# Three up-projection chunks of every odd expert move from the weight ring into buffers of their own

## The chip, the cores and the metric

One core of a Trainium2 chip runs the whole program. The metric is the device time of one execution in microseconds (us). Five engines work side by side: TensorE (PE in the rows, with its weight loads as PEld), VectorE (DVE), ScalarE (ACT), GpSimd (POOL) and SyncE (SP), which here only issues transfers. Sixteen DMA engines move the data between HBM and the on-chip memory (SBUF).

## The reference

One encoder layer on 512 tokens and 16 meta tokens, 1024 wide, in float32: a token mixer (a gated linear recurrence and a latent attention, gated and projected back), then a mixture of experts, then a last normalisation.

```python
h = h + mixed @ w_out[l]
h = h + moe(rms_norm(h, norm_ffn[l]), w_router[l], b_router[l], w1[l], b1[l], w2[l], b2[l])
return rms_norm(h, norm_final)[:, N_META:]
# moe: the 4 best of 32 experts for each token; for an expert e and its tokens:
hid = x_pad[toks] @ w1[e] + b1[e]
glu = jnp.minimum(hid[..., :D_FF], SWIGLU_LIMIT)
lin = jnp.clip(hid[..., D_FF:], -SWIGLU_LIMIT, SWIGLU_LIMIT)
act = glu * jax.nn.sigmoid(SWIGLU_ALPHA * glu) * (lin + 1)
return (act @ w2[e] + b2[e]).astype(jnp.float32) * wts[:, None]
```

For one expert `w1[e]` is 1024 x 2048 (8 MiB) and `w2[e]` is 1024 x 1024 (4 MiB). All 32 experts are used, so 384 MiB of expert weights are read once each.

## The kernel before

The program is written by hand: each engine has its own instruction list, and semaphores order them. The first 0 to 590 us are the mixer (the front end). The router and the tables of tokens follow, and from 669 us on the 32 experts, one after the other in an order by the number of their tokens (`ids_i` holds the order, so SP reads an expert's number before it issues its loads; expert 1 below means the second in that order). The numbers of 32-row groups of tokens of the experts are 3, 3, 2, 3, 3, 2, ..., 2, 2 (`GROUPS`).

The weights live in `ring`, 12 slots of 1 MiB, which hold exactly one expert: a w1 chunk (128 of the 1024 input rows) fills one slot, eight chunks make w1; four slots hold w2 in two halves of 2 MiB. TensorE works in the order up(e), that is eight chunks of w1, then down(e - 1), the eight pieces of w2 of the expert before. When it is done with chunk k it counts `w1_used` up (for the last chunk `pe_hid`), and `w2_used` and `pe_y` in the same way for w2. SP issues all weight loads on one queue, and each waits for the release of the slots that it overwrites:

- expert 0: four loads of 2 MiB, at 590 us, into slots that the front end has left (L643); its w2 in two loads (L646), when the output projection has left its slots;
- expert 1: eight loads of 1 MiB, each when expert 0's chunk is used (L694);
- expert 2: four loads of 2 MiB (L643);
- experts 3 to 31, in a loop: `load_up`, two loads of 4 MiB, the first when the expert before is done with its chunks 0 to 3, the second when it is done with all eight (L664); `load_down`, two loads of 2 MiB (L646).

TensorE waits before chunks 0 and 4 for a half (`up`, L2501; for the first three experts more often). Ahead of an expert GpSimd gathers its tokens from `xt_dram` with three (or two) indirect transfers (L961), VectorE transposes them (L1854), and TensorE starts. Behind it GpSimd scatters the expert's output rows to `y_dram` (L987). At the very end the rows of `y_dram` come back into ring slots as planes (L722, L724) and are added up.

Two tiles of the front end are not used by the experts: `h_keep` (1 MiB; last read by the attention's products), and `uT_sb` (a little over 2 MiB), of which the router uses a part, the tables of tokens another, and the end of the program a third (`token_no`, `mine`). `gain_l`, the gain of the last normalisation, is loaded at 590 us into `at_sb`. In the front end GpSimd forms sums of gate weights (`weight_sums`, L913 to L918) that TensorE's products (L2378) wait for.

Of the kernel before, what the change touches and what calls it, by code (L numbers as in the profile page):

```python
# [13 lines left out]
P = 128  # L14
# [174 lines left out]
def build(ctx, nc, x, meta, norm_mix, w_in, m_b_i, m_b_f, m_norm, w_m_proj, a_norm_q,  # L189
# [81 lines left out]
    const_in, if_in, cq_in, rope_in = map(sem, ("const_in", "if_in", "cq_in", "rope_in"))  # L271
    x_turned_in = [sem(f"x_turned_in{n}") for n in range(3)]
    x_tile_in = [sem(f"x_tile_in{m}") for m in range(MT + 1)]
# [54 lines left out]
    ov_e, ov_b, drow_f = col(OVW), col(OVW), col(MT, TOPK)  # L328
    gT = view(uT_sb, 2 * D, P)
    tab_e = view(uT_sb, 2 * D + 256, TT, 32, 2)  # L330
    key_row, above = view(uT_sb, 2 * D + 448, E), view(uT_sb, 2 * D + 480, E)
    short, ov_short = view(uT_sb, 2 * D + 512, E), view(uT_sb, 2 * D + 544, OVW)
    key_col, rank_col = view(uT_sb, 2 * D + 568, 1), view(uT_sb, 2 * D + 569, 1)
    above_all = view(uT_sb, 0, E, E)
    zeros = view(at_sb, 2 * D, D)
# [150 lines left out]
    xtT = [view(uT_sb, n * D, KT, P) for n in range(2)]  # L486
    sq_junk = view(uT_sb, KT * T - D, D)
# [3 lines left out]
    ov_cmp, ov_tmp = view(uT_sb, 0, OVW, E), view(uT_sb, D, OVW, E)  # L491
    b2_sb = view(low_sb, 1024, D)
# [59 lines left out]
    def _(sp):  # L552
# [5 lines left out]
        def load_turned(n):  # L558
            k0, k1 = K_CHUNKS[n]
            sp.dma_start(uT_sb[:, k0 * TK:k1 * TK], x_turned[:, k0 * TK:k1 * TK]).then_inc(x_turned_in[n], 16)  # L560

# [85 lines left out]

        def load_up_pairs(i, e):

            for c in range(4):  # L650
                if c < 3:
                    sp.wait_ge(w1_used, i * (KT - 1) + (2 * c + 3 - KT))
                else:
                    sp.wait_ge(pe_hid, i)
                load_w1(c, e)

# [31 lines left out]
        load_w2(1, 0)  # L688
        for k in range(KT):
            if k < KT - 1:  # L690
                sp.wait_ge(w1_used, k + 1)
            else:
                sp.wait_ge(pe_hid, 1)
            sp.dma_start(w1_c[k].rearrange("p c n -> p (c n)"), w1v[:, 1:2, k, :].rearrange("p e n -> p (e n)")).then_inc(chunk_in[k], 16)  # L694
        sp.wait_ge(pos_used, IDS_KNOWN)
# [3 lines left out]

        load_up_pairs(2, expert_of(2))  # L700
# [362 lines left out]
    def _(act):  # L1063
# [248 lines left out]
    def _(dve):  # L1312
# [15 lines left out]
        for n, (k0, k1) in enumerate(K_CHUNKS):  # L1328
            dve.wait_ge(x_turned_in[n], 16)
            for k in range(k0, k1):  # L1330
                nc.vector.tensor_scalar(uT[:, k, :], uT[:, k, :], g_mix[:, k:k + 1], None, ALU.mult).then_inc(ut_ready, 1)
# [681 lines left out]
    def _(pe):  # L2013
# [481 lines left out]

        def up(e, n, k, g, at=0, pieces=4):
            if k % pieces == 0:
                pe.wait_ge(chunk_in[k], 16 if k % 2 else e * 16 + 16)
            for t in range(g):
                for j in range(4):  # L2500
                    last = nc.tensor.matmul(PS[32 * j:32 * j + 32, at + t, :].rearrange("p (c n) -> p c n", c=2), xgT[n][:, k, 32 * t:32 * t + 32],  # L2501
                                            w1_c[k][:, :, j * QR:(j + 1) * QR], start=k == 0, stop=k == KT - 1)
            last.then_inc(pe_hid if k == KT - 1 else w1_used, 1)
# [14 lines left out]
        def step(i, r, same_banks=True):  # L2518

            e, n = i * PERIOD + r, r % 2  # L2520
            pe.wait_ge(xgT_ready, e + 1)
            up_start(e, n, same_banks)
            for k in range(KT):
                up(e, n, k, groups_at(i, r), pieces=PIECES.get(i * PERIOD + r, 4) if isinstance(i, int) else 4)
            down(e - 1, groups_at(i, r - 1))
# [13 lines left out]
        for k in range(KT):  # L2539
            up(0, 0, k, TT, Y_BANK, PIECES[0])  # L2540
# [51 lines left out]
        with pe.If(over > 0):  # L2592
            pe.wait_ge(last_added, MT)
            with pe.Fori(0, over) as n:
# [3 lines left out]
                for k in range(KT):  # L2598
                    up(n + E, 0, k, TT)
                down(n + E, TT, landed=(n + E) * 16)  # L2600
# [22 lines left out]
```

## Time and profile before

| | us |
|---|---|
| three runs, median (lowest to highest) | 1691.28 (1689.91 to 1694.38) |
| the profiled execution | 1691.85 |
| its span | 1690.2 |
| TensorE busy in the span | 1576.7 (93%) |
| TensorE's wait for weights in up (L2501) | 62.1 |
| mean granted TensorE clock | 0.978 |

The span is what the profiler records between the first and the last instruction; some 1.6 us of the profiled execution lie around it. The page gives for 40 slices of the span how busy each engine is and what the DMA engines move; the chain that ended last is followed back from the end to whatever released each step.

### The profile page before, as it was taken

Reading aid. Unit: us, or ns where it says so; the run is one execution under the profiler, and the core shown is the slowest. Engines: PE = TensorE matmul, PEld = TensorE weight load, DVE = VectorE, ACT = ScalarE, POOL = GpSimd, SP = SyncE. Lnnn points to the kernel's source line nnn. Section 1 sums busy time; section 2 is a strip of 40 time slices with the busy share of each in tenths; the row PEclk is TensorE's granted clock in tenths of the full one; section 3 lists DMA queues with packets and bytes.
Section 4 is the critical chain, followed back from the end, with each engine's and each line's share of the span. In section 5 each row is a group of like instructions: output and inputs, shape, how many; then the busy total and the mean of one; then the engine's idle time right before and its main releaser. Section 6 shows DMA issues by size and latency. Waiting matters only on the chain.

```text
span 1690.2 us, 33518 instructions
## 1 busy us (share of the span) xinstructions
PE 1576.7 (93%) x14281; PEld 853.7 (51%) x14281; DVE 667.8 (40%) x1191; ACT 205.1 (12%) x442; POOL 419.9 (25%) x452
## 2 busy tenths in 40 slices
PE   7999999999999998999899898989899998998887
PEld 5778887677678854343333333433333333333334
DVE  5665658566565435622213221312213222313125
ACT  2211112233220011000000000100000000000001
POOL 1543235121229414121211211121211211211201
PEclk9999999999999997999999999999999999999999
DMA  7442333111144354999999999999999999999997
GB/s 264 153 138 86 126 115 94 45 50 40 50 149 104 99 238 145 372 394 428 425 422 430 422 423 412 417 420 431 420 397 428 423 427 407 419 428 405 422 428 294
DMA packets 91985, 498.21 MB, mean 295 GB/s; under 512 B 9296, under 2 KB 58688, under 8 KB 74016
## 3 DMA queue, kind: packets, MB, share of 16 engines
q1 hardware_dynamic: 78320, 463.06, 67.9%
q0 software_dynamic: 13040, 32.61, 5.6%
q8 instruction: 111, 1.82, 0.4%
q10 hardware_dynamic: 496, 0.56, 0.1%
q14 instruction: 18, 0.15, 0.0%
HBM read 477.56 MB, written 23.89 MB: 297 GB/s over the span
## 4 chain that ended last, share of the span: by engine, by line
PE 68%; DMA 26%; issue 2%; DVE 1%; POOL 1%; ACT 0%; SPq 0%; POOLq 0%; ACTq 0%; DVEq 0%
PE PS L2501 25%; DMA ring<-in_w 24%; PE PS L529 9%; PE PS L2092 8%; PE PS L2513 7%; PE PS L2378 6%; PE PS L2407 3%; PE PS L2321 2%; PE PS L2343 2%; DMA ring<-y_dram 1%; PE PS L2325 1%; PE PS L2310 1%; PE PS L2044 1%; DMA x_sb<-in_x 1%; PE PS L2588 1%
## 5 line engine op out<-in xcount | busy, mean ns | idle before, releaser
L2501 PE MATMUL PS<-ring,mix_sb 128*32 128x512 f32 x5376 | 610.0, 612 | 63.3 <-DMA ring<-in_w 62.1
L2501 PEld LDWEIGHTS PS<-ring,mix_sb 128*32 128x32 f32 x5376 | 173.3, 113 | 482.5 <-issue 391.0
L2513 PE MATMUL PS<-ring,hm_sb 128*32 128x256 f32 x5376 | 296.3, 379 | 0.8 <-DMA ring<-in_w 0.7
L1913 DVE TENSOR_TENSOR low_sb<-PS,low_sb 128x1536 f32<-128x1536 f32 (+1 forms) x32 | 49.8, 1557 | 605.8 <-PE PS L2501 605.8
L2513 PEld LDWEIGHTS PS<-ring,hm_sb 128*32 128x32 f32 x5376 | 172.3, 110 | 132.3 <-issue 19.0
L1016 POOL COPY ints<-ints 128x3 int32 (+1 forms) x30 | 5.6, 185 | 677.4 <-ACT hm_sb L1256 677.4
L1250 ACT ACTIVATE hm_sb<-hm_sb 128x768 f32<-128x768 f32 (+1 forms) x32 | 24.5, 765 | 709.0 <-DVE hm_sb L1915 709.0
L961 POOL DMA_INDIRECT mix_sb<-xt_dram,ints x84 | 86.3, 1027 | 61.4 <-POOL ints L1003 23.9
L987 POOL DMA_INDIRECT y_dram<-hm_sb,ints x80 | 80.7, 1009 | 44.4 <-POOL ints L1016 25.5
L1926 DVE STREAM_TRANSPOSE hm_sb<-mix_sb 128x768 f32<-128x768 f32 (+1 forms) x32 | 45.2, 1414 | 74.5 <-PE PS L2513 74.5
L1854 DVE STREAM_TRANSPOSE mix_sb<-mix_sb 128x768 f32<-128x768 f32 (+1 forms) x32 | 45.9, 1433 | 32.8 <-DMA mix_sb<-xt_dram,ints 32.8
L2407 PE MATMUL PS<-ring,mix_sb 128*128 128x512 f32 x128 | 56.8, 595 | 0.0
L529 PE MATMUL PS<-ring,uT_sb 128*128 128x256 f32 x256 | 56.0, 379 | 0.0
L529 PEld LDWEIGHTS PS<-ring,uT_sb 128*128 128x128 f32 x256 | 48.3, 190 | 6.6 <-issue 0.2
L529 PE MATMUL PS<-uT_sb,ring 128*128 128x280 f32 (+2 forms) x176 | 50.0, 444 | 0.0
L1256 ACT COPY hm_sb<-PS 128x768 f32<-128x768 f32 (+1 forms) x32 | 23.0, 719 | 193.6 <-PE PS L2513 193.6
L2092 PE MATMUL PS<-uT_sb,ring 128*128 128x256 f32 x192 | 44.1, 379 | 0.0
L868 POOL TENSOR_TENSOR ring<-ring 128x512 f32<-128x512 f32 x8 | 10.1, 1266 | 131.9 <-PE PS L2092 131.9
L529 PEld LDWEIGHTS PS<-uT_sb,ring 128*128 128x128 f32 x176 | 33.2, 190 | 16.3 <-issue 12.0
L2092 PEld LDWEIGHTS PS<-uT_sb,ring 128*128 128x128 f32 x192 | 35.8, 190 | 5.8 <-issue 1.4
L2092 PE MATMUL PS<-x_sb,ring 128*128 128x256 f32 x160 | 37.7, 382 | 0.0
L1921 DVE SCALAR_TENSOR_TENSOR mix_sb<-low_sb,tabs,hm_sb 128x256 f32<-128x256 f32 x84 | 36.1, 481 | 3.0
(418 smaller groups left out, 1794.9 us busy)
## 6 DMA issues: line engine op xcount, KB each, us to landing
ring<-in_w SPq DMA_DIRECT2D x58, 4096.0 KB, 20.2
ring<-in_w SPq DMA_DIRECT2D x72, 2048.0 KB, 21.4
ring<-in_w_in SPq DMA_DIRECT2D x24, 512.0 KB, 5.4
ring<-in_w_in SPq DMA_DIRECT2D x8, 1024.0 KB, 5.3
y_dram<-at_sb POOLq DMA_DIRECT2D x4, 2048.0 KB, 10.4
ring<-in_w SPq DMA_DIRECT2D x8, 1024.0 KB, 5.3
ring<-y_dram SPq DMA_DIRECT2D x3, 2048.0 KB, 22.7
x_sb<-in_x SPq DMA_DIRECT2D x8, 512.0 KB, 8.5
```

What stands on the lines that cost most here:

```text
L529: last = nc.tensor.matmul(out, w, r, start=n == 0, stop=n == len(pairs) - 1)
L961: pool.indirect_dma_start(out=xg[n][:, t, :], out_offset=None, in_=xt_dram, in_offset=bass.IndirectOffsetOnAxis(ap=idx[t], axis=0), bounds ...
L987: pool.indirect_dma_start(out=y_dram, out_offset=bass.IndirectOffsetOnAxis(ap=idx[:, t:t + 1], axis=0), in_=y_sb[n][:, t, :], in_offset=No ...
L1854: V.transpose(xgT[n].rearrange("p k (t c) -> p t k c", t=TT)[:, 0:g], xg[n].rearrange("p t (c k) -> p t k c", k=KT)[:, 0:g]).then_inc(xgT_ ...
L1913: V.tensor_tensor(hid, PS[:, at:at + g, :], b1_row.unsqueeze(1).broadcast_to([P, g, 2 * QR]), ALU.add).then_inc(hid_used, 1)
L1921: V.scalar_tensor_tensor(act_sb[:, t, :], l_sb[:, t, :], gates(t), s_sb[:, t, :], ALU.mult, ALU.mult).then_inc(act_ready, 1)
L1926: V.transpose(actT.rearrange("p k (t c) -> p t k c", t=TT)[:, 0:g], act_sb.rearrange("p t (c k) -> p t k c", k=KT)[:, 0:g]).then_inc(actT_ ...
L2092: last = nc.tensor.matmul(PS[:, b, h * TH:(h + 1) * TH], w[:, k, :], x[:, k, :], start=k == 0, stop=k == KH - 1)
L2378: last = nc.tensor.matmul(PS[:, 4 * n + b, h * TH:(h + 1) * TH], w[:, k, :], x[:, k, :], start=k == 0, stop=k == KH - 1)
L2407: last = nc.tensor.matmul(bank(2 * (m % 2) + c), mixT[:, k, m * P:(m + 1) * P], w_o[:, k, c * BANK:(c + 1) * BANK], start=k == 0, stop=k = ...
L2501: last = nc.tensor.matmul(PS[32 * j:32 * j + 32, at + t, :].rearrange("p (c n) -> p c n", c=2), xgT[n][:, k, 32 * t:32 * t + 32], w1_c[k][ ...
L2513: last = nc.tensor.matmul(PS[32 * j:32 * j + 32, Y_BANK + t, 0:QR], actT[:, k, 32 * t:32 * t + 32], w2_in[k // 2][:, k % 2, j * QR:(j + 1) ...
```

## The change

Chunks 0, 1 and 2 of the experts 1, 3, 5, ..., 29 no longer go into the ring. Chunks 0 and 1 have a place in `uT_sb`, chunk 2 has one in `h_keep` (`w1_lead`). For even experts and for expert 31 the chunks stay in the ring. The ring slots of chunks 0 to 2 are now filled for the next even expert, two experts ahead, as soon as the even expert before has used them, and the new buffers for the next odd expert as soon as the odd expert before has used them. Chunk 2 of expert 1 is loaded in the front end, chunks 0 and 1 once the router's last product is out. Per expert the loads become 2 MiB, 1 MiB, 1 MiB, 4 MiB for w1 (before: 4 and 4) and 2 and 2 for w2 as before. TensorE waits before the chunks 0, 2, 3 and 4. To free `uT_sb`, the small tables move to `at_sb`, the squares for the router's norm are written to `xt`, and `gain_l` is loaded behind the expert loop, by ScalarE.

```diff
+    w1_lead = [view(uT_sb, 0, 2, FF), view(uT_sb, SLOT, 2, FF), view(h_keep, 0, 2, FF)]
...
         sp.wait_ge(ao_ready, H + 1)
         sp.dma_start(w_o, wop).then_inc(wo_in, 16)
+        sp.dma_start(h_keep[:, :], w1v[:, 1:2, 2, :].rearrange("p e n -> p (e n)")).then_inc(lead_in[1], 16)
...
         sp.dma_start(gain_f, norm_ffn.partition_broadcast(P)).then_inc(gains_in, 16)
-        sp.dma_start(gain_l, norm_final.partition_broadcast(P)).then_inc(gains_in, 16)
...
+        def load_first(i, e, ahead, used):
+
+            dst, done = (uT_sb[:, 0:2 * SLOT], lead_in[0]) if ahead else (w1_pair[0], chunk_in[0])
+            sp.wait_ge(w1_used, used * (KT - 1) + 2)
+            sp.dma_start(dst, w1v[:, bass.ds(e, 1), 0:2, :].rearrange("p e k n -> p (e k n)")).then_inc(done, 16)
+            dst, done = (h_keep[:, :], lead_in[1]) if ahead else (w1_c[2].rearrange("p c n -> p (c n)"), chunk_in[2])
+            sp.wait_ge(w1_used, used * (KT - 1) + 3)
+            sp.dma_start(dst, w1v[:, bass.ds(e, 1), 2, :].rearrange("p e n -> p (e n)")).then_inc(done, 16)
...
+        def load_rest(i, e):
+
+            load_chunk(i, e, LEAD)
+            sp.wait_ge(pe_hid, i)
+            sp.dma_start(w1_half[1], w1v[:, bass.ds(e, 1), 4:8, :].rearrange("p e k n -> p (e k n)")).then_inc(chunk_in[4], 16)
...
+        sp.wait_ge(pe_lg, MT)
+        sp.dma_start(uT_sb[:, 0:2 * SLOT], w1v[:, 1:2, 0:2, :].rearrange("p e k n -> p (e k n)")).then_inc(lead_in[0], 16)
...
-        with sp.Fori(3, E) as i:
-            load_up(i, expert_of(i))
-            load_down(i - 1, expert_of(i - 1))
+        with sp.Fori(1, E // 2 - 2) as j:
+            load_first(j * 2 + 2, expert_of(j * 2 + 2), False, j * 2)
+            load_rest(j * 2 + 1, expert_of(j * 2 + 1))
+            load_down(j * 2, expert_of(j * 2))
+            load_first(j * 2 + 3, expert_of(j * 2 + 3), True, j * 2 + 1)
+            load_rest(j * 2 + 2, expert_of(j * 2 + 2))
+            load_down(j * 2 + 1, expert_of(j * 2 + 1))
...
         act.dma_start(token_no, c_token.partition_broadcast(P)).then_inc(token_in, 16)
+        act.dma_start(gain_l, norm_final.partition_broadcast(P)).then_inc(gains_in, 16)
```

The instruction lists show the same. First SP in the front end, behind the load of the output projection's weights (`in_w_out`), before the change:

```order
L630 DMA ring<-in_w_out 128x8x1024 [waits ao_ready]
L627 DMA ring<-in_w_in 128x8x128 [waits pe_g]
L627 DMA ring<-in_w_in 128x8x128
L627 DMA ring<-in_w_a_proj 128x8x128 [waits pe_g]
L627 DMA ring<-in_w_a_proj 128x8x128
```

And SP at the same place after it:

```order
L631 DMA ring<-in_w_out 128x8x1024 [waits ao_ready]
L632 DMA h_keep<-in_w1 128x2048
L628 DMA ring<-in_w_in 128x8x128 [waits pe_g]
L628 DMA ring<-in_w_in 128x8x128
L628 DMA ring<-in_w_a_proj 128x8x128 [waits pe_g]
L628 DMA ring<-in_w_a_proj 128x8x128
```

A load of 1 MiB has come in between the projection's 4 MiB and the next gate weights. Next SP at the start of the expert stage, before the change (`in_w1` and `in_w2` are the expert weights; 128x2048 is 1 MiB, 128x4096 is 2 MiB):

```order
L646 DMA ring<-in_w2 128x4096 [waits pe_h]
L677 DMA xt_dram<-hm_sb 128x1024 [waits xt_ready]
L646 DMA ring<-in_w2 128x4096
L694 DMA ring<-in_w1 128x2048 [waits w1_used] x7
L694 DMA ring<-in_w1 128x2048 [waits pe_hid]
```

And SP at that place after it, down to the loads that wait for expert 1:

```order
L647 DMA ring<-in_w2 128x4096
L705 DMA uT_sb<-in_w1 128x4096 [waits pe_lg]
...
L653 ISA [waits w1_used]
L653 DMA ring<-in_w1 128x4096
L656 ISA [waits w1_used]
L656 DMA ring<-in_w1 128x2048
L664 DMA ring<-in_w1 128x2048 [waits w1_used] x4
L664 DMA ring<-in_w1 128x2048 [waits pe_hid]
...
L653 DMA uT_sb<-in_w1 128x4096
```

A load of 2 MiB no longer waits for expert 0, and the first load that does waits for two chunks. Last SP's loop, of before (one expert; 128x8192 is 4 MiB):

```order
L664 ISA [waits w1_used]
L664 DMA ring<-in_w1 128x8192
L664 ISA [waits pe_hid]
L664 DMA ring<-in_w1 128x8192
...
L646 ISA [waits w2_used]
L646 DMA ring<-in_w2 128x4096
L646 ISA [waits pe_y]
L646 DMA ring<-in_w2 128x4096
```

And the first half of the loop after it (one expert of the two):

```order
L653 DMA ring<-in_w1 128x4096
...
L656 DMA ring<-in_w1 128x2048
...
L664 ISA [waits w1_used]
L664 DMA ring<-in_w1 128x2048
L670 ISA [waits pe_hid]
L670 DMA ring<-in_w1 128x8192
...
L647 DMA ring<-in_w2 128x4096
...
L647 DMA ring<-in_w2 128x4096
```

Six loads for an expert stand where four did, and the first two of them are for the expert after the next.

## Rows read from the trace of the kernel before

**Rows 1.** The page's 40 slices: DMA busy in tenths, and GB/s moved.

```profile
DMA  7442333111144354999999999999999999999997
GB/s 264 153 138 86 126 115 94 45 50 40 50 149 104 99 238 145 372 394 428 425 422 430 422 423 412 417 420 431 420 397 428 423 427 407 419 428 405 422 428 294
```

**Rows 2.** Stretches: length, engines' busy time (instructions), granted clock, DMA share, GB/s.

```profile
675.00:734.00 59.00, 59.00 (x684) 21.91 (x680) 33.84 (x51) 3.78 (x8) 13.09 (x15) 1.00 0.97 375
734.00:760.00 26.00, 26.00 (x344) 11.32 (x340) 6.19 (x8) 2.03 (x4) 7.10 (x9) 1.00 0.97 398
760.00:1640.00 880.00, 797.80 (x9576) 306.63 (x9572) 213.25 (x245) 58.70 (x111) 154.88 (x196) 0.97 1.00 421
```

**Rows 3.** Who waited for whom: us in total, times, longest.

```profile
PE PS L2501 <- DMA ring<-in_w: 62.1, 26, 5.1
```

**Rows 4.** The chain that ended last: start, us, what.

```profile
664.14 3.23 DMA mix_sb<-xt_dram,ints
...
669.00 6.97 PE PS L2501 x48
...
1638.09 7.12 PE PS L2501 x64
...
1645.22 22.70 DMA ring<-y_dram
```

**Rows 5.** SP's timeline, merged: start, us, what it issued.

```profile
655.81 0.43 SPq L646 DMA_DIRECT2D ring<-in_w  x1
673.47 21.04 SPq L694 DMA_DIRECT2D ring<-in_w  x8
...
720.28 5.52 SPq L646 DMA_DIRECT2D ring<-in_w  x2
732.68 7.21 SPq L664 DMA_DIRECT2D ring<-in_w  x2
```

**Rows 6.** Stretches of 1 us, as Rows 2.

```profile
664.00:665.00 1.00, 0.28 (x2) 0.18 (x2) 0.49 (x3) 0.34 (x2) 0.86 (x1) 0.50 1.06 121
...
667.00:668.00 1.00, 0.78 (x8) 0.11 (x4) 0.60 (x1) 0.00 (x0) 0.74 (x1) 0.50 0.03 1
...
680.00:681.00 1.00, 1.00 (x44) 0.99 (x41) 0.00 (x0) 0.00 (x0) 0.00 (x0) 1.00 0.67 123
```

**Rows 7.** Stretches in which loads of 1, 2 and 4 MiB move, as Rows 2.

```profile
687.00:690.00 3.00, 3.00 (x32) 0.91 (x28) 0.00 (x0) 0.00 (x0) 2.39 (x3) 1.00 1.00 408
713.00:716.00 3.00, 3.00 (x44) 1.26 (x40) 1.80 (x2) 0.00 (x0) 0.00 (x0) 1.00 1.01 431
760.00:780.00 20.00, 18.93 (x244) 7.87 (x240) 8.16 (x9) 2.02 (x4) 0.81 (x2) 1.00 1.02 433
```

**Rows 8.** Timelines of POOL and DVE: expert 1's last gather, and its transpose.

```profile
686.60 1.00 POOL L961 DMA_INDIRECT mix_sb<-xt_dram,ints  x1 [0.31 <-issue]
...
692.30 1.60 DVE L1854 STREAM_TRANSPOSE mix_sb<-mix_sb 128x768 f32<-128x768 f32 x1 [9.16 <-DMA mix_sb<-xt_dram,ints]
```

**Rows 9.** Timelines of SP, POOL and PE in the front end.

```profile
490.68 0.37 SPq L630 DMA_DIRECT2D ring<-in_w_out  x1
...
509.81 1.26 POOL L913 TENSOR_TENSOR ring<-ring 128x512 f32<-128x512 f32 x1 [9.06 <-DMA ring<-in_w_in]
...
513.73 1.27 POOL L918 TENSOR_TENSOR ring<-ring 128x512 f32<-128x512 f32 x1
...
516.86 5.34 PE L2378 MATMUL PS<-x_sb,ring 128*128 128x256 f32 x24
```

**Rows 10.** DMA issues by line: count, KB each, median us to landing.

```profile
at_sb<-in_norm_final SPq DMA_DIRECT2D x1, 512.0 KB, 5.7
```

**Rows 11.** The chain at a turn of PE's loop, and two stretches as Rows 2.

```profile
1027.21 5.68 issue
...
1040.00:1048.00 8.00, 8.00 (x80) 2.39 (x76) 0.00 (x0) 0.00 (x0) 0.00 (x0) 1.00 0.94 370
...
1300.00:1400.00 100.00, 93.61 (x1176) 36.21 (x1172) 26.67 (x32) 7.03 (x14) 17.44 (x22) 0.98 1.01 427
```

More of the change, by code:

```diff
@@ L271, in build @@
     const_in, if_in, cq_in, rope_in = map(sem, ("const_in", "if_in", "cq_in", "rope_in"))
-    x_turned_in = [sem(f"x_turned_in{n}") for n in range(3)]
+    lead_in = [sem(f"lead_in{n}") for n in range(3)]
     x_tile_in = [sem(f"x_tile_in{m}") for m in range(MT + 1)]
@@ L328, in build @@
     ov_e, ov_b, drow_f = col(OVW), col(OVW), col(MT, TOPK)
[L329 to L334, printed above, removed]
+    gT = view(uT_sb, 2 * SLOT, P)
+    tab_e = view(at_sb, D, TT, 32, 2)
+    key_row, above = view(at_sb, D + 192, E), view(at_sb, D + 224, E)
+    short, ov_short = view(at_sb, D + 256, E), view(at_sb, D + 288, OVW)
+    key_col, rank_col = view(at_sb, D + 312, 1), view(at_sb, D + 313, 1)
+    above_all = view(at_sb, 0, E, E)
     zeros = view(at_sb, 2 * D, D)
@@ L515, in build @@
     done = [planes[m][:, 0, :] for m in range(MT)]
+    w1_lead = [view(uT_sb, 0, 2, FF), view(uT_sb, SLOT, 2, FF), view(h_keep, 0, 2, FF)]
+    LEAD = len(w1_lead)
     w1_half = [view(ring, slot(n), 4 * SLOT) for n in (0, 8)]
@@ L646, in load_w2, with load_chunk @@
             sp.dma_start(dst[c], w2v[:, bass.ds(e, 1), 4 * c:4 * c + 4, :].rearrange("p e k n -> p (e k n)")).then_inc(chunk_in[sems[c]], 16)
[L648 to L655, printed above, removed]
+        def load_first(i, e, ahead, used):
[5 more added lines that the diff above has]
+            sp.dma_start(dst, w1v[:, bass.ds(e, 1), 2, :].rearrange("p e n -> p (e n)")).then_inc(done, 16)
+        def load_chunk(i, e, k):
+            if k < KT - 1:
+                sp.wait_ge(w1_used, i * (KT - 1) + (k + 2 - KT))
+            else:
+                sp.wait_ge(pe_hid, i)
+            sp.dma_start(w1_c[k].rearrange("p c n -> p (c n)"), w1v[:, bass.ds(e, 1), k, :].rearrange("p e n -> p (e n)")).then_inc(chunk_in[k], 16)
+        def load_rest(i, e):
+            load_chunk(i, e, LEAD)
+            sp.wait_ge(pe_hid, i)
+            sp.dma_start(w1_half[1], w1v[:, bass.ds(e, 1), 4:8, :].rearrange("p e k n -> p (e k n)")).then_inc(chunk_in[4], 16)
         def load_up(i, e):
@@ L698, in expert_of @@
             return sp.value_load(ids_i[0:1, bass.ds(n, 1)], min_val=0, max_val=E - 1)
-        load_up_pairs(2, expert_of(2))
-        load_down(1, 1)
-        with sp.Fori(3, E) as i:
-            load_up(i, expert_of(i))
-            load_down(i - 1, expert_of(i - 1))
+        expert_2 = expert_of(2)
+        load_first(2, expert_2, False, 0)
+        for k in range(LEAD, KT):
+            load_chunk(1, 1, k)
+        load_first(3, expert_of(3), True, 1)
+        load_chunk(2, expert_2, LEAD)
+        for c in range(2, 4):
+            if c < 3:
+                sp.wait_ge(w1_used, 2 * c + 2 + KT - 1)
+            else:
+                sp.wait_ge(pe_hid, 2)
+            load_w1(c, expert_2)
+        load_down(1, 1)
+        with sp.Fori(1, E // 2 - 2) as j:
[5 more added lines that the diff above has]
+            load_down(j * 2 + 1, expert_of(j * 2 + 1))
+        load_first(E - 2, expert_of(E - 2), False, E - 4)
+        load_rest(E - 3, expert_of(E - 3))
+        load_down(E - 4, expert_of(E - 4))
+        load_rest(E - 2, expert_of(E - 2))
+        load_down(E - 3, expert_of(E - 3))
+        load_first(E - 1, expert_of(E - 1), False, E - 2)
+        load_rest(E - 1, expert_of(E - 1))
+        load_down(E - 2, expert_of(E - 2))
         last_expert = expert_of(E - 1)
@@ L1328, in _ @@
         for n, (k0, k1) in enumerate(K_CHUNKS):
-            dve.wait_ge(x_turned_in[n], 16)
+            dve.wait_ge(lead_in[n], 16)
             for k in range(k0, k1):
@@ L2494, in up_start, with up_landed, up @@
             last.then_inc(pe_b1, 1)
-        def up(e, n, k, g, at=0, pieces=4):
-            if k % pieces == 0:
+        def up_landed(e, i, r, k, pieces):
+            ahead = r % 2 == 1 and not (isinstance(e, int) and e == E - 1)
+            if k == 0 or k == 2:
+                if ahead:
+                    pe.wait_ge(lead_in[k // 2], i * (8 * PERIOD) + (8 * r + 24))
+                elif r % 2 == 1:
+                    pe.wait_ge(chunk_in[k], 8 * E + 16)
+                else:
+                    pe.wait_ge(chunk_in[k], i * (8 * PERIOD) + (8 * r + 16))
+            elif k == LEAD:
+                if not isinstance(e, int) or e >= 1:
+                    pe.wait_ge(chunk_in[k], i * (16 * PERIOD) + 16 * r)
+            elif k >= 4 and k % pieces == 0:
                 pe.wait_ge(chunk_in[k], 16 if k % 2 else e * 16 + 16)
+            return w1_lead[k] if ahead and k < LEAD else w1_c[k]
+        def up(e, n, k, g, w1_k, at=0):
             for t in range(g):
@@ L2501, in up @@
                     last = nc.tensor.matmul(PS[32 * j:32 * j + 32, at + t, :].rearrange("p (c n) -> p c n", c=2), xgT[n][:, k, 32 * t:32 * t + 32],
-                                            w1_c[k][:, :, j * QR:(j + 1) * QR], start=k == 0, stop=k == KT - 1)
+                                            w1_k[:, :, j * QR:(j + 1) * QR], start=k == 0, stop=k == KT - 1)
             last.then_inc(pe_hid if k == KT - 1 else w1_used, 1)
@@ L2523, in step @@
             for k in range(KT):
-                up(e, n, k, groups_at(i, r), pieces=PIECES.get(i * PERIOD + r, 4) if isinstance(i, int) else 4)
+                w1_k = up_landed(e, i, r, k, PIECES.get(e, 4) if isinstance(i, int) else 4)
+                up(e, n, k, groups_at(i, r), w1_k)
             down(e - 1, groups_at(i, r - 1))
@@ L2539, in _ @@
         for k in range(KT):
-            up(0, 0, k, TT, Y_BANK, PIECES[0])
+            up(0, 0, k, TT, up_landed(0, 0, 0, k, PIECES[0]), Y_BANK)
             if k == 1:
@@ L2598, in _ @@
                 for k in range(KT):
-                    up(n + E, 0, k, TT)
+                    if k == 0:
+                        pe.wait_ge(chunk_in[0], n * 16 + (8 * E + 32))
+                    elif k == 4:
+                        pe.wait_ge(chunk_in[4], (n + E) * 16 + 16)
+                    up(n + E, 0, k, TT, w1_c[k])
                 down(n + E, TT, landed=(n + E) * 16)
```

16 lines of the change are left out of this document (5 added, 11 removed).

## The prediction

> **What bounds the kernel.** I read the 40 slices first: up to the sixteenth the DMA engines are half idle, and from the eighteenth on, where the experts begin, they move some 420 GB/s with a busy share of 9 tenths or more [rows 1]. So I read stretches next. In the 880 us from 760 to 1640 the DMA share is 1.00 at 421 GB/s, while TensorE is busy for 798 of them [rows 2]; the list of waits says for what it stands still: 62.1 us in 26 waits for weights [rows 3]. The expert stage is bound by the bytes of the weights. TensorE follows it, and has those 62 us to spare.
>
> The chain shows the two ends of the stage. At the front expert 0's tokens are gathered, land 3.23 us after the last issue, and TensorE starts at 669.00. At the end the last w1 chunks land at 1638.09, and the first planes of `y_dram`, which come through the same queue, at 1667.9, 22.70 us after 1645.22 [rows 4]. Nothing behind that depends on the weights. Whatever makes the full queue end earlier makes the kernel that much shorter, and whatever adds bytes or idle time to it makes it longer.
>
> Between 675 and 760 the queue isn't full yet. From 675 to 734 it moves 375 GB/s and from 734 to 760 398 [rows 2], since expert 0's and 1's slots come free one by one: the first load for expert 1 is issued at 673.47, one chunk later the engines have a hole (123 GB/s in the microsecond from 680) [rows 5, 6]. The last hole lies ahead of 732.68: expert 1's second w2 half is issued at 725.6 or so (the second of two that begin at 720.28 and take 5.52) and needs 4.9 us at 431 GB/s; the next load, expert 3's first 4 MiB, is issued only at 732.68, when expert 2's first four chunks are used [rows 5, 7]. From there on the queue never runs dry as a whole.
>
> **The change, part by part.**
>
> *Head start.* When the queue has become full for good, chunks 0 to 2 of expert 3 are already there: 3 MiB or 3.15 MB that were to come. At 421 GB/s [rows 2] that is 7.5 us. Behind that point a quarter of an expert's worth of store more changes no rate by itself, since the queue was full anyhow.
>
> *The last hole.* Expert 4's first chunks now wait for expert 2's second chunk, not its fourth, and are issued before 730.5, when the w2 half is through. The hole of 2.1 us (732.68 less 730.5) goes. The thin stretch behind it (26 us at 398 and not 421, 1.4 us) [rows 2] should go with it. Together 3.5 us. The holes ahead of it stay: releases by experts 0 and 1 set them in both kernels. That the first of these loads now waits for two chunks (it was one) delays nothing behind it, since all 8 MiB come free at the same times.
>
> *Smaller pieces.* For 29 experts 4 MiB that came as one load come as 2, 1 and 1. Stretches that move only one kind show 433 GB/s for 4 MiB, 431 for 2 MiB and 408 for 1 MiB [rows 7]. If those are the rates behind a full queue, an expert costs 2.10 MB x (1/431 - 1/433) = 0.02 us and 2.10 MB x (1/408 - 1/433) = 0.30 us more, 9.3 us for 29. The other bound is 0: the 408 comes from a queue that held one load at a time, with restarts like that at 680. From 4 to 2 MiB the loss is 0.5%; twice that for the next halving would be 2.6 us in all. I take 4, nearer to the lower value, because in the loop always several loads are queued. The Trainium skill (DMA: Bandwidth & Descriptors, "Measured") speaks against the change more loudly: it gives 341 GB/s for a transfer of 1 MB and 425 for 16 MB. By that rate the two 1 MiB pieces would cost 1.3 us for each expert, and my sum would end 34 us higher; the 408 of this trace, with hardly any queue, already disagrees.
>
> *The first gather.* The lead load of 2 MiB goes out right behind 655.81. The two w2 loads ahead of it are through at about 664 (121 GB/s in that microsecond, 1 in that from 667) [rows 5, 6], so it moves from 664 to 669, just when expert 0's gather had the engines to itself. The nearest row for a gather beside a busy queue is expert 1's: its last transfer is issued at 686.60 and the transpose starts at 692.30, 5.7 us later, and not 3.23 [rows 4, 8]. That is 2.5 us more beside 1 MiB loads, whose rows are half as long as those of 2 MiB. The upper bound is the lead load's own 5, the lower 0. I take 3. TensorE's start, all releases and the filling of the queue shift with it, so it counts in full; queued behind are only VectorE's transpose and the first matmuls.
>
> *The front end's 1 MiB.* It stands behind the 4 MiB of `w_o` (490.68) and ahead of gate weights for which GpSimd waits until 509.81; its four sums then end at 515.00, and TensorE needs them at 516.86 [rows 9]. 1 MiB at 408 to 433 is 2.5 us, the cover 1.9: 0.6 us of TensorE, which has no other slack there. Bounds 0 and 2.5.
>
> *`gain_l`.* Its 512 KB [rows 10] were loaded when the engines were idle, and are now loaded beside experts 30 and 31: 0.52 MB at 421 is 1.2 us of the full queue. Lower bound 0.
>
> *At nothing:* TensorE's more frequent waits and SP's third read of an expert number per expert. The 62 us of TensorE's waiting [rows 3] hide the first; without that cover two more waits for each of 29 experts, at the 0.31 us that POOL's issue takes in [rows 8] for want of a row of TensorE's, would be 18 us. SP only waits for releases.
>
> **Sum.** -7.5 - 3.5 + 4 + 3 + 0.6 + 1.2 = -2.2 us. Against the profiled execution's 1691.85 (span 1690.2) that is 1689.7; the median of the runs is 0.6 lower, so 1689.1.
>
> **Rivals.** What a measurement of this kernel can tell from no change is about 0.3%, 5.1 us.
>
> *Faster:* the store of 15 MiB for 12 also fills what dips there are in the loop. When TensorE turns its loop it stands for 5.68 us, and some 13 us later the queue is thin (370 GB/s for 8 us), while the best 100 us run at 427 [rows 11]. All 880 us at 427 would be 12.5 us more, 1676.6; a quarter of that is enough for a gain over 0.3%. Against it: the share over the whole stage is 1.00 [rows 2], so the engines that finish last had hardly any holes to fill. The same side is reached if pieces and gather both cost nothing (1682).
>
> *Slower:* the 1 MiB pieces don't stream behind a full queue either. The place is every expert's chunks 2 and 3. With the other terms as above it turns the sign beyond 0.3% from 0.39 us per expert (11.3 us), that is from 402 GB/s for 1 MiB; at the 408 of rows 7 the time is 1694.4. By a restart like that at 680 for each of two loads more per expert, some 0.7 us each (1 - 123/421), it would be 41 us, 1726. For it: the rows of 1 MiB are the lowest. Against it: 2 MiB loads run at 431 as soon as two are queued. By the Trainium skill's table above (DMA: Bandwidth & Descriptors) the same rival ends at 1723; of this rival's chance I give that a tenth.
>
> *The lead is lost again:* at the end expert 31 has no lead buffer, so the 3 MiB have to be made good if the queue runs dry there. That gives back 7.5 us, 1696.6, but needs TensorE to be late by the 9 MiB (22 us) that are queued when expert 30 begins.
>
> **How the numbers follow.** No change within 0.3% (my sum, with bounds of its terms that mostly cancel): 0.64. Faster: 0.25. Slower: 0.11, of which the pieces have 0.08 and the lost lead 0.03. The sum with all costs at their low ends is 1680.3 (1691.3 less 11.0), with pieces at 9.3 and the gather at 5 it is 1696.4. I leave out a tenth on either side: 1682 to 1696.
>
> **What would show it.** Right, if in the new profile the DMA rate from 675 to 760 is above 390 GB/s, the stage behind it still runs at 415 to 421, TensorE's first expert starts 2 to 4 us later after a gather that lands 5 to 7 us after its last issue, TensorE stands about half a microsecond near 517, and the last w1 chunks land 1 to 4 us earlier. The prediction is wrong if the rate of the loop differs: below 414 the pieces cost more, above 424 the deeper queue fills holes that I didn't count.

## The result, and the profile after

The changed kernel's median is 1697.26 us (8 runs, 1695.23 to 1701.15). The kernel before, run beside it, has 1694.28 (8 runs, 1689.91 to 1694.62). The ratio is 1.0029, with a 95% interval of 1.0017 to 1.0041: some 5 us slower, at the edge of what a measurement of this kernel can tell. (The medians alone give 1.0018 and the means 1.0028, because the runs of before lie in two groups, 1689.9 to 1691.3 and 1694.2 to 1694.6.) The prediction was 1689.1 with a range of 1682 to 1696.0, so it missed in size and in sign: 2.2 us faster was forecast. Its likeliest outcome, no change within 0.3%, holds for the ratio by a hair. And 3.0 of the 8.2 us by which the number was off lie in the median of before, which was 1691.28 when the prediction was made. The profiled execution took 1696.26 us, with a span of 1694.6, which is 4.4 us more than that of before.

The stretches of the changed kernel (length, engines' busy time, granted clock, DMA share, GB/s), the last two for its end:

```profile
664.00:672.00 8.00, 3.55 (x19) 1.01 (x18) 1.57 (x8) 0.59 (x3) 5.93 (x6) 0.50 0.97 333
672.00:684.00 12.00, 8.24 (x60) 2.06 (x62) 3.91 (x5) 1.87 (x2) 0.00 (x0) 0.69 0.03 6
675.00:734.00 59.00, 58.17 (x656) 21.42 (x660) 36.62 (x56) 5.54 (x9) 8.45 (x9) 0.96 0.84 329
734.00:760.00 26.00, 26.00 (x348) 11.32 (x340) 6.63 (x9) 2.02 (x4) 7.53 (x9) 1.00 1.01 411
760.00:1640.00 880.00, 800.77 (x9624) 306.50 (x9613) 213.99 (x245) 58.80 (x111) 159.43 (x202) 0.97 1.00 418
...
1641.94:1645.00 3.06, 3.06 (x16) 0.79 (x20) 0.00 (x0) 0.00 (x0) 0.00 (x0) 0.50 1.01 428
1645.00:1650.00 5.00, 5.00 (x48) 1.40 (x44) 0.00 (x0) 0.00 (x0) 0.00 (x0) 0.95 1.01 426
```

Its chain, at the start and at the end of the expert stage:

```profile
665.44 8.69 DMA mix_sb<-xt_dram,ints
674.15 1.56 DVE mix_sb L1889
675.76 7.20 PE PS L2552 x48
...
1617.31 24.59 DMA ring<-in_w
1641.94 8.81 PE PS L2552 x64
...
1672.37 3.65 PE PS L2640 x16
```

Its timelines of POOL, PE and SP in the front end and at the start of the expert stage:

```profile
512.17 1.27 POOL L947 TENSOR_TENSOR ring<-ring 128x512 f32<-128x512 f32 x1 [11.35 <-DMA ring<-in_w_in]
...
516.42 1.59 POOL L952 TENSOR_TENSOR ring<-ring 128x512 f32<-128x512 f32 x1
...
518.07 5.45 PE L2414 MATMUL PS<-x_sb,ring 128*128 128x256 f32 x24 [0.95 <-POOL ring L952]
...
657.59 0.43 SPq L705 DMA_DIRECT2D uT_sb<-in_w  x1
683.20 0.35 SPq L653 DMA_DIRECT2D ring<-in_w  x1
```

And who waited for whom in it (us in total, times, longest):

```profile
PE PS L2552 <- DMA ring<-in_w: 61.6, 21, 8.2
```

What is to be seen, in the order of time:

- **Front end.** The product that started at 516.86 [rows 9] starts at 518.07, 1.2 us later, of which 0.95 are an idle wait for GpSimd's sums. The sums start 2.36 us later (512.17, was 509.81), and the last two take 1.6 us each and not 1.27.
- **The gather.** Its last transfer lands 8.69 us after the issue, where it was 3.23 [rows 4]: 5.46 more. Until 672 the DMA engines move the lead load beside it (333 GB/s). Expert 0 starts at 675.76, 6.76 later than at 669.00.
- **An idle stretch.** From 672 to 684 the engines move 6 GB/s. The lead load is through, and the next load waits for two chunks of an expert that starts late (683.20, was 673.47 [rows 5]).
- **The full queue.** From 760 to 1640 it runs at 418 GB/s and not at 421 [rows 2], with TensorE's wait for weights unchanged in sum (61.6 and 62.1 [rows 3]).
- **The end.** TensorE goes on with the last w1 half, as it lands, at 1641.94, 3.85 us later than at 1638.09 [rows 4]. TensorE stood 8.2 us before it, its granted clock was 0.50 (1.2 GHz) when it went on, and the 64 matmuls take 8.81 us where they took 7.12.

Counted in bytes: the head start is 3.15 MB. From 675 to 734 the changed kernel moves (375 - 329) x 59 = 2.7 MB less, from 734 to 760 (411 - 398) x 26 = 0.3 MB more. So it is only 0.8 MB, or 1.9 us at 421 GB/s, ahead when the queue is full; the prediction had 7.4 us (11.0 less the 3.6 of gather and front end). In the 880 us that follow it loses 3 x 880 = 2.6 MB, or 6.3 us. The two together are 4.4 us, against the 3.85 by which the last half is late. They agree better than they had to: a rate that is rounded to 1 GB/s leaves 0.4 MB, or 1 us, open in 880 us for each of the two traces, and kernels whose loops are loaded as before show 420 and 421 there (b_gain_late and before).

### The profile page after: what moved, and what is told of

Same layout as the page of the kernel before. It is cut to its first block, busy times and chain, and to the rows that moved or that the text cites. A ratio compares the mean times of both kernels' runs of the same rounds, so it can differ in the third digit from the quotient of the medians.

```text
span 1694.6 us, 33833 instructions
## 1 busy us (share of the span) xinstructions
PE 1576.0 (93%) x14281; PEld 851.5 (50%) x14281; DVE 671.5 (40%) x1191; ACT 205.3 (12%) x442; POOL 420.8 (25%) x452
## 4 chain that ended last, share of the span: by engine, by line
PE 67%; DMA 27%; issue 2%; POOL 2%; DVE 1%; ACT 0%; SPq 0%; POOLq 0%; ACTq 0%; DVEq 0%
PE PS L2552 26%; DMA ring<-in_w 25%; PE PS L530 9%; PE PS L2128 8%; PE PS L2564 6%; PE PS L2414 4%; PE PS L2443 3%; PE PS L2357 2%; PE PS L2379 2%; PE PS L2361 1%; PE PS L2346 1%; DMA ring<-in_w_in 1%; PE PS L2080 1%; DMA x_sb<-in_x 1%; PE PS L2640 1%
## 5 line engine op out<-in xcount | busy, mean ns | idle before, releaser
L2552 PE MATMUL PS<-ring,mix_sb 128*32 128x512 f32 x4416 | 509.3, 617 | 68.2 <-DMA ring<-in_w 61.6
L2552 PEld LDWEIGHTS PS<-ring,mix_sb 128*32 128x32 f32 x4416 | 143.0, 114 | 420.8 <-issue 328.5
L2552 PE MATMUL PS<-uT_sb,mix_sb 128*32 128x512 f32 x640 | 71.4, 592 | 0.0
L2552 PEld LDWEIGHTS PS<-uT_sb,mix_sb 128*32 128x32 f32 x640 | 20.4, 110 | 42.0 <-issue 39.2
```

## The experiments

Each ratio is to runs of the kernel before that ran beside it: 1694.28 us for the changed kernel, 1691.06 to 1691.37 for the others. Ratios, not medians, are compared below. That the changed kernel's is sound is borne out by its nearest relatives, which ran with the others: a_keep_later, a_first_two and a_end have 1.0030 to 1.0035.

| kernel | median, us | ratio (95% interval) |
|---|---|---|
| changed kernel | 1697.26 | 1.0029 (1.0017 to 1.0041) |
| a_lead_late | 1695.25 | 1.0020 (1.0007 to 1.0033) |
| a_lead_table | 1691.93 | 1.0005 (0.9996 to 1.0014) |
| a_keep_later | 1696.80 | 1.0031 (1.0021 to 1.0041) |
| a_both_late | 1689.68 | 0.9989 (0.9980 to 0.9997) |
| b_pieces | 1696.37 | 1.0030 (1.0019 to 1.0042) |
| b_pieces_1111 | 1698.55 | 1.0042 (1.0029 to 1.0055) |
| b_gain_late | 1691.78 | 1.0002 (0.9993 to 1.0011) |
| a_first_two | 1696.91 | 1.0035 (1.0022 to 1.0048) |
| a_end | 1696.69 | 1.0030 (1.0019 to 1.0041) |
| two_lead | 1689.46 | 0.9988 (0.9979 to 0.9996) |
| two_lead_end | 1687.59 | 0.9977 (0.9969 to 0.9986) |
| three_end | 1688.94 | 0.9990 (0.9981 to 0.9998) |

The theory after the result had two halves: what the lead load does to expert 0 is paid in full (front), and the smaller loads cost about what was predicted (pieces). The rival was that the pieces alone make the loss, and that TensorE's 62 us of waiting swallow a late start.

**When the lead load starts.** First it was made to wait for expert 0's gather.

```diff
         sp.wait_ge(pe_lg, MT)
+        sp.wait_ge(xg_in[0], 16 * TT)
         sp.dma_start(uT_sb[:, 0:2 * SLOT], w1v[:, 1:2, 0:2, :]...
```

> The changed kernel, but the lead load into uT_sb waits for expert 0's gather to land. Theory front (the lead load delays the gather by 5.5 us, and everything behind it shifts): the gather lands 3 to 4 us after its last issue, expert 0 starts near 670, the 2 MiB then fill the time in which the DMA engines stood idle (672 to 683), and the kernel is 4 to 6 us faster than the changed one, so 0.1 to 0.3% faster than before. Rival pieces (the smaller loads in the loop eat the gain, the shift at the front is caught up by TensorE's 62 us of waiting): within 1.5 us of the changed kernel, still 0.2 to 0.3% slower than before.

The ratio of 1.0020 (1.0007 to 1.0033) is what the rival expected, and the front theory, which had this run faster than before, missed. But its chain shows that the edit didn't do what it was meant for, to let expert 0 run undisturbed:

```profile
672.34 7.62 DMA tab_dram<-tabs,ints
679.98 5.25 DMA at_sb<-tab_dram
685.37 1.38 PE PS L2603 x48
```

The gather was free, but now bulk loads of 2 MiB lay beside the next two small transfers. The lead load, issued at 670.03, ran beside POOL's last scatter of the token tables to `tab_dram`, which took 7.62 us to land. So ACT's read of the table began only at 679.98, right behind the issue of expert 2's first ring load, and took 5.25 (reads of that table took 2.5 at most in the kernel before). TensorE waits for that table after expert 0's third chunk. SP's timeline shows how the gain was lost: the first of these loads is 3.4 us earlier than in the changed kernel, the third, at 691.23, no longer (690.86 there).

```profile
679.78 0.36 SPq L653 DMA_DIRECT2D ring<-in_w  x1
683.53 0.34 SPq L656 DMA_DIRECT2D ring<-in_w  x1
691.23 10.63 SPq L664 DMA_DIRECT2D ring<-in_w  x5
```

So the lead load was put behind the table as well.

```diff
         sp.wait_ge(xg_in[0], 16 * TT)
+        sp.wait_ge(tab_in, 16)
```

> The changed kernel, but the lead load into uT_sb waits for expert 0's gather and for the table that ACT reads back from tab_dram. Theory front (each small transfer of the chain gather, scatter, table read is held up by 2 MiB beside it, and what expert 0 loses is paid in full at the end): the scatter lands about 3.5 us after its last issue, the table 1.7 us after its issue, TensorE doesn't wait for it, expert 2 starts near 726 instead of 732, and the kernel is 5 to 6 us faster than the changed one, level with before (ratio 0.998 to 1.001). Rival pieces (the front is caught up in TensorE's 62 us of waiting; only the smaller loads cost): ratio 1.002 to 1.003 as before this edit.

The ratio is 1.0005 (0.9996 to 1.0014), 4.1 us less than the changed kernel's, and the two intervals don't touch. Its chain at the start of the expert stage:

```profile
665.68 2.68 DMA mix_sb<-xt_dram,ints
668.38 1.57 DVE mix_sb L1891
670.00 8.26 PE PS L2554 x48
```

The gather lands after 2.68 us as without a bulk load, and TensorE no longer waits for the table. The start of expert 2 in the changed kernel, in a_lead_late and in a_lead_table, in this order:

```profile
732.34 0.40 PE L2528 MATMUL PS<-b_part,b_sel 128*32 128x512 bf16 x4
732.46 0.40 PE L2529 MATMUL PS<-b_part,b_sel 128*32 128x512 bf16 x4
728.23 0.40 PE L2530 MATMUL PS<-b_part,b_sel 128*32 128x512 bf16 x4
```

Expert 2 starts 4.1 us earlier than in the changed kernel, though not near 726 as expected. TensorE goes on with the last w1 half at 1641.94, 1641.21 and 1638.14 in the three: in a_lead_late nothing had been gained at expert 2, and so next to nothing at the end. The rival, with 1.002 to 1.003 for this run, falls: a late start is paid for at the end.

**The load into `h_keep`.** It was moved from the front end to behind expert 0's w1 loads, alone and together with the lead load behind the table.

```diff
         sp.dma_start(w_o, wop).then_inc(wo_in, 16)
-        sp.dma_start(h_keep[:, :], w1v[:, 1:2, 2, :]...
...
         for c in range(4):
             load_w1(c, 0)
+        sp.dma_start(h_keep[:, :], w1v[:, 1:2, 2, :]...
```

> The changed kernel, but the 1 MiB load into h_keep stands behind expert 0's w1 loads instead of behind w_o. Theory front: GpSimd's gate sums end 1.3 us earlier again and the kernel is 1 to 1.5 us faster than the changed one; the DMA engines have nothing else to do where the load now goes. Rival (those 1.3 us are caught up before the experts): the same as the changed kernel within 0.5 us.

> Both late: the lead load into uT_sb behind the table, the load into h_keep behind expert 0's w1 loads. Theory front: 1.2 us less than the run with only the first edit, ratio 0.997 to 1.000. Rival pieces: 1.002 to 1.003.

Timelines of POOL and PE in a_keep_later, at the product of [rows 9]:

```profile
516.04 1.59 POOL L952 TENSOR_TENSOR ring<-ring 128x512 f32<-128x512 f32 x1
...
518.38 2.97 PE L2414 MATMUL PS<-x_sb,ring 128*128 128x256 f32 x13
```

(The second line is cut off at 521, with 13 of the 24 products.) TensorE's wait for POOL is gone there, but this execution had lost its time before that point (518.38 is 1.5 us later than 516.86, and so is TensorE's start on the matmuls ahead of the product), as others of the front end had: among the kernels with an undisturbed gather the traces have expert 0's start anywhere from 667.05 to 672.12. So one trace can't show 1.2 us of it. Nor can the times, alone: a_keep_later is level with the changed kernel. Beside the other edit the step is 1.0005 to 0.9989, 2.7 us with intervals that overlap by a hair. The two give opposite answers on a term of 1 us. That the load costs something is shown by the wait: TensorE stands there for GpSimd's sums in all five kernels with the early load (0.95, 1.01, 1.25, 1.26 and 2.29 us), and in none of the nine without it.

**The pieces.** The kernel before, with only the loop's first half of w1 split, at the same releases: 2 MiB (`load_w1(0, e)`), then 1 and 1. TensorE waits for each piece, as in the changed kernel.

```diff
                 if c == 0:
                     sp.wait_ge(w1_used, i * (KT - 1) + (5 - KT))
...
+                if c == 0:
+                    load_w1(0, e)
+                    sp.dma_start(w1_c[2]...
+                    sp.dma_start(w1_c[3]...
...
+            elif pieces == 4 and k == 2:
+                pe.wait_ge(chunk_in[k], e * 16 + 16)
...
```

> The kernel before, with only the first 4 MiB half of each expert from 3 on split into 2, 1 and 1 MiB, issued at the same release. Prediction: 4 us slower than before (bounds 0 and 9.3; 38 by the Trainium skill's rate for 1 MB, DMA: Bandwidth & Descriptors, Measured). Theory front: 2 to 4 us. Rival pieces: 6 to 9 us, 0.35 to 0.55% slower, with the stretch from 760 to 1640 at 417 to 418 GB/s.

> The kernel before with the first half of each expert from 3 on as four loads of 1 MiB, issued at the same release. If a byte in a 1 MiB load costs (2.1 MB per expert gave 5 us): 4.2 MB, 9 to 11 us slower than before. If a load costs (two more gave 5 us): three more, 7 to 8 us. If only the order on the queue mattered: 5 us as with 2, 1 and 1.

By its ratio b_pieces costs 5.1 us (3.2 to 7.1), b_pieces_1111 7.1 (4.9 to 9.3). The long stretch in b_pieces, and TensorE's last w1 half:

```profile
760.00:1640.00 880.00, 799.23 (x9560) 308.00 (x9552) 213.52 (x245) 58.72 (x111) 154.91 (x196) 0.96 1.00 419
...
1642.33 8.65 PE L2510 MATMUL PS<-ring,mix_sb 128*32 128x512 f32 x64 [8.22 <-DMA ring<-in_w]
```

The DMA share is 1.00, the rate 419 GB/s, and the same late last half follows with a wait of 8.2 us before it, without any lead buffer. The rate alone would not show the loss, since two_lead_end, which has no loads of 1 MiB in its loop, has 419 there too; the times do. TensorE's more frequent waits add no idle time there: it is busy for 799.23 us of the stretch, and was for 797.80 [rows 2]. By number of loads the two runs agree: 58 more cost 0.09 us each, 87 more 0.08. By bytes in loads of 1 MiB the second should have cost twice the first; the intervals speak against that, but not strongly enough to settle it. The Trainium skill (DMA: Bandwidth & Descriptors, "Measured") gives 341 GB/s for a transfer of 1 MB issued from GpSimd; an estimate from that rate makes b_pieces 38 us slower. This case's trace doesn't agree: SP's loads are one behind the other in a full queue, and there it is 5.1.

**`gain_l` late.**

```diff
-        sp.dma_start(gain_l, norm_final.partition_broadcast(P)).then_inc(gains_in, 16)
...
         act.dma_start(token_no, c_token.partition_broadcast(P)).then_inc(token_in, 16)
+        act.dma_start(gain_l, norm_final.partition_broadcast(P)).then_inc(gains_in, 16)
```

> The kernel before, with only gain_l loaded late, from ACT's queue behind token_no. Prediction: 1.2 us slower. Lower bound: 0, if the 512 KB find a place beside the full queue.

0.3 us, from 1.2 us faster to 1.9 slower: both bounds of the term fit, and it is small.

**The first ring load.** In the changed kernel it waits for two chunks. Here it was split, each part with a release of its own.

```diff
-        load_first(2, expert_2, False, 0)
+        for k in range(3):
+            sp.wait_ge(w1_used, k + 1)
+            sp.dma_start(w1_c[k]..., w1v[:, bass.ds(expert_2, 1), k, :]...).then_inc(chunk_in[k], 16)
```

> The changed kernel, with expert 2's first load of 2 MiB as two loads, each at its own release, so that the first ring load of the kernel waits for one chunk. Prediction (the wait for two chunks delays nothing behind it, since a later hole ends at the same time): within 1 us of the changed kernel, ratio 1.002 to 1.004. Rival (the idle time at 683 counts): 1 MiB earlier, 2.5 us faster, ratio 1.001 to 1.002.

Level with the changed kernel (1.0035 and 1.0029). Stretches of this run, the last two for the idle time and what follows it:

```profile
664.00:675.00 11.00, 3.67 (x18) 1.03 (x22) 2.99 (x6) 1.55 (x4) 4.91 (x5) 0.50 0.57 197
675.00:734.00 59.00, 59.00 (x672) 21.68 (x668) 35.43 (x54) 4.33 (x8) 9.49 (x10) 0.98 0.88 341
...
672.00:684.00 12.00, 9.75 (x76) 2.57 (x80) 5.64 (x8) 1.87 (x2) 0.00 (x0) 0.77 0.36 132
684.00:694.00 10.00, 10.00 (x134) 3.73 (x130) 2.56 (x9) 0.00 (x0) 3.92 (x4) 1.00 0.81 311
```

The idle stretch has some load in it now (6 GB/s in the changed kernel), and the next ten microseconds have less (377 there). From 664 to 734 the two kernels move the same: 197 x 11 + 341 x 59 = 22.3 MB here, 246 x 11 + 329 x 59 = 22.1 MB there (246 GB/s is the changed kernel's rate from 664 to 675). That holds although expert 0 starts 1.5 us earlier here (674.25, was 675.76). What was issued ahead of a later hole only moved the hole.

**The end.** Expert 31's last 4 MiB of w1 as two loads, so that TensorE goes on before all of it has landed.

```diff
-        load_rest(E - 1, expert_of(E - 1))
+        load_rest(E - 1, expert_of(E - 1), 2)   # chunks 4-5, then 6-7
```

> The changed kernel with expert 31's last 4 MiB of w1 as two loads of 2 MiB. There TensorE waits 8.2 us for the 4 MiB, its granted clock is 0.50 afterwards, and its last 64 up matmuls take 8.8 us where the kernel before needed 7.1 behind a wait of 1.6. Theory clock and size (half of these matmuls can run some 5 us earlier, the other half at full clock): TensorE ends that step 3 to 5 us earlier, until the y_dram planes bound the tail; 1 to 3 us faster than the changed kernel, ratio 1.001 to 1.002. Rival (the planes bound the tail in the changed kernel too): ratio 1.003 as the changed one.

TensorE's timeline at that place:

```profile
1636.05 3.64 PE L2558 MATMUL PS<-ring,mix_sb 128*32 128x512 f32 x32 [1.56 <-DMA ring<-in_w]
1640.96 3.64 PE L2558 MATMUL PS<-ring,mix_sb 128*32 128x512 f32 x32 [1.27 <-DMA ring<-in_w]
...
1670.95 3.72 PE L2646 MATMUL PS<-ring,ct 128*128 128x256 f32 x16 [0.85 <-DMA ring<-y_dram]
```

The waits are short, the matmuls run at full clock, and this step ends 6 us earlier (at 1644.6, was 1650.75). But then the planes of `y_dram` bound the tail, so that its first long group starts only 1.4 us earlier (1670.95, was 1672.37), in a run whose expert 0 also started 1.1 us earlier. The time doesn't show it: 1.0030, with an interval of some 2 us to either side. So by this trace the slow last step costs the changed kernel 1.4 us at most, and likely less; the times can't tell so little.

**A lead of two chunks.** Without the third chunk there are no loads of 1 MiB in the loop (2, 2 and 4 MiB for an expert), and `h_keep` has room for `gain_l`, which is loaded early again. The lead load stands behind the table.

```diff
-    w1_lead = [..., view(uT_sb, SLOT, 2, FF), view(h_keep, 0, 2, FF)]
+    w1_lead = [..., view(uT_sb, SLOT, 2, FF)]
...
-            load_chunk(i, e, LEAD)
+            sp.wait_ge(w1_used, i * (KT - 1) + (5 - KT))
+            load_w1(1, e)
```

> A lead of two chunks instead of three: nothing in h_keep but gain_l, which is loaded early again; each expert from 2 on comes as 2, 2 and 4 MiB, no 1 MiB loads; the lead load waits for gather and table. Theory front with pieces at 5 us: 2.1 MB of head start are worth 5 us, the 2 MiB loads cost 1 us or less, so 3 to 5 us faster than before, ratio 0.997 to 0.998. Rival pieces alone: the price of the pieces is gone and nothing else moves, ratio 0.999 to 1.001.

> The kernel with a lead of two chunks, and expert 31's last 4 MiB of w1 as two loads. Its last half landed 3.7 us earlier than before, but TensorE's 64 matmuls behind it took 9.6 us at a granted clock of 0.50 to 0.74 at first. Theory clock and size: 1 to 2.5 us less than without the split, ratio 0.9970 to 0.9985. Rival: 0.9988 as without it.

> Lead of three chunks with both late loads, even experts' first three chunks as one load of 3 MiB (one load less for every even expert), and the end split. If each load more costs 0.08 us (58 more cost 5.0 us, 87 more 7.1): 15 loads less are worth 1.2 us, the end 1 to 2.5, from 0.9989 to 0.9965 to 0.9980. If size and not number costs, 2.1 MB of each second expert less in 1 MiB pieces: about the same for the pieces, so this run tells only of the end and of the best version.

two_lead is faster than before by 2.0 us, where 3 to 5 were expected. Its interval (0.9979 to 0.9996) reaches both the 0.998 of the front theory and the 0.999 of the rival, so this time doesn't decide between them. TensorE at the start of expert 0 and at the end in two_lead, and the clock at the end:

```profile
670.23 7.01 PE PS L2550 x48
...
1634.42 9.61 PE L2550 MATMUL PS<-ring,mix_sb 128*32 128x512 f32 x64 [6.70 <-DMA ring<-in_w]
```

```profile
1634.40:1638.00 3.60, 3.58 (x20) 0.95 (x24) 0.00 (x0) 0.00 (x0) 0.00 (x0) 0.50 0.96 410
```

The last half lands 3.67 us earlier than before, though expert 0 starts 1.23 us later. Together that is 4.9 us, and the head start of 2.1 MB at 421 GB/s is worth 5.0. But the step behind the last half takes 9.61 us, 2.5 more than in the kernel before, after a stand of 6.70. With the end split (two_lead_end) the ratio is 0.9977 (0.9969 to 0.9986): 3.9 us faster than before and 8.8 faster than the changed kernel by their ratios, the lowest ratio here. That the split itself gave the last 1.9 us isn't certain, since the intervals of two_lead and two_lead_end overlap. The stretches of two_lead_end:

```profile
675.00:734.00 59.00, 58.97 (x688) 22.07 (x684) 33.86 (x51) 3.67 (x7) 14.26 (x16) 1.00 1.01 414
734.00:760.00 26.00, 26.00 (x348) 11.32 (x340) 6.32 (x8) 2.03 (x4) 5.93 (x8) 1.00 1.01 424
760.00:1640.00 880.00, 798.62 (x9633) 310.42 (x9627) 216.18 (x249) 59.33 (x112) 154.88 (x196) 0.97 1.00 419
```

414 and 424 GB/s are what the head start was to bring between 675 and 760 (375 and 398 before [rows 2]). three_end, with 3 MiB ahead and more pieces, gives 0.9990, less than expected; its times spread from 1685.87 to 1692.61, and it tells nothing about number against size of the loads.

## Why the prediction was wrong, point by point

| term | predicted, us | found, us | from |
|---|---|---|---|
| head start | -7.5 | -7.5 | 3.15 MB are there, by the loads' places; not measured by itself |
| last hole | -3.5 | -0.8 | rate from 734 to 760; at most this, see below |
| smaller pieces | +4 | +5.1 | b_pieces |
| first gather | +3 | +5.5 | chain; 4.1 came back in a_lead_table |
| front end's 1 MiB | +0.6 | +1.2 | TensorE's start at 518.07 |
| `gain_l` | +1.2 | +0.3 | b_gain_late |
| tail behind the last half | 0 | +0.5 | chain: 30.4 us from 1641.94 to 1672.37, 29.9 from 1638.09 to 1667.97 |
| sum | -2.2 | +4.3 | span: +4.4; ratio: +4.9 |

The terms are from different runs with an uncertainty of some 2 us each, so their sum is nearer to the span than it had to be.

- **Head start: right, and not the question.** The bytes were ahead (two_lead's last half bears out their worth), but a shift of everything behind 669 by 6.76 us took most of them back: where the prediction wanted more than 390 GB/s from 675 to 760, the queue moved 354 (329 and then 411).
- **The first gather: mechanism right, size wrong.** The prediction took expert 1's gather as the nearest row (5.7 us beside 1 MiB loads) and added 2.5, then took 3 with 5, the lead load's own length, as upper bound. It was 5.5. The gather landed only when the bulk load was through as well (the DMA engines are idle from 673 on, the gather has landed at 674.13), not half-way. This is the first step that failed: the term for the gather's wait was mis-sized, 3 for 5.5. And only the gather was counted as exposed, while there is a chain of three there: gather, scatter of the tables, read of the table. In the changed kernel itself the gather alone was held up long enough to matter; a_lead_late showed that a bulk load beside the other two holds expert 0 up too. The Trainium skill (DMA: Bandwidth & Descriptors, "Queues, rings and completion order") says that an engine takes turns between the queue rows it has work for, packet by packet; that a gather crawls along with the load beside it agrees, though no run here shows packets taking turns. That the shift "counts in full" was right: a_lead_table has expert 2 start 4.1 us earlier and is 4.1 us faster.
- **The last hole: not there.** The prediction worked out that the w2 half issued at 725.6 was through at 730.5, and called the time to 732.68 empty. The kernel before shows otherwise in that stretch:

```profile
730.50:732.68 2.18, 2.18 (x24) 0.67 (x20) 0.00 (x0) 0.00 (x0) 1.30 (x3) 1.00 0.96 374
```

374 GB/s at a share of 0.96: other loads still stood in the queue, so that half began later than it was issued. At most (421 - 374) x 2.18 = 0.1 MB or 0.2 us were to be had there, and not 2.1. This is the second step that failed: a hole that was worked out from the time of an issue. Of the 3.5 us at most the gain of the stretch behind came, (411 - 398) x 26 = 0.34 MB, 0.8 us, and even that isn't shown. b_gain_late, whose weight loads are those of the kernel before, has this from 734 to 760:

```profile
734.00:760.00 26.00, 26.00 (x348) 11.29 (x344) 6.20 (x8) 2.02 (x4) 6.60 (x9) 1.00 0.98 413
```

So the changed kernel's 411 lies within what the same loads show without any lead (398 and 413). The kernels in which the lead load no longer disturbs the start have 421 to 424 there (a_lead_table, a_both_late, two_lead, two_lead_end, three_end).

- **"Delays nothing behind it": right**, by a_first_two.
- **Smaller pieces: right**, 4 for 5.1 us, and the rival that 1 MiB loads don't stream behind a full queue (11.3 us and more) fell, as did the one that a deeper store fills the loop's dips: the rate did not rise (418, and 419 in b_pieces without the store). The rival that the lead is lost at the end fell too: the queue doesn't run dry there (428 GB/s at a share of 1.01 from 1641.94).
- **Front end and `gain_l`: right within their bounds**, and too small for the times. Of the front end's term the trace shows the mechanism, the sums that come 2.36 us later.
- **The end.** The prediction had nothing there. With the first half in pieces TensorE gets its early chunks sooner and then stands 8.2 us before one load of 4 MiB, where it had stood 5.1 before the first half and 1.6 before the second; the granted clock is 0.50 when it goes on, on the last step, with nothing to cover it. b_pieces has the same. In the kernel before that price was paid on the half ahead of it (8.77 us for 64 matmuls behind the stand of 5.1). The slow last step cost half a microsecond of the span here, since the tail had waited for the planes before.

Gather and hole are the steps that failed: 2.5 and at least 2.7 of the 6.5 us between -2.2 and +4.3. The gather is shown by an experiment, the hole by the trace of before alone. Why a gather waits for nearly the whole of a load beside it stays open.

## What to carry to other kernels

A stretch in which the DMA engines look idle may be needed by small transfers: look which of them run in a chain there, and put a bulk prefetch behind the last of them. Splitting loads in a full queue had a price here, some 0.08 us for each load more, so a buffer that needs no smaller loads can be worth as much as a larger one that does. A hole in a queue is read from the rate in that stretch, not worked out from when a load was issued. And a difference of a few GB/s between two traces is compared first with a kernel whose loads there are unchanged.

## What was not expected of the hardware

- A bulk load of 2 MiB held each small transfer beside it nearly until it was through itself: a gather landed after 8.69 us (after), where it takes 2.68 to 3.23 alone (a_lead_table, before), and a table read after 5.25 us (a_lead_late), where it takes 2.5 at most (before).
- After TensorE stood for 6.70 us (two_lead) and 8.2 us (after) its granted clock was 0.50, that is 1.2 GHz of 2.4, for the first 3 us and more, and 64 matmuls of 7.1 us took 9.6 and 8.8.
